# A hybrid attention layer on eight cores: the gates' projection in two groups of four pieces in place of four groups of two

## The chip, the cores and the metric

The kernel runs on all 8 cores of one Trainium2 chip. Each core runs the same program on its own data, and the cores don't talk to each other. The metric is the device time in microseconds (us) of the slowest core, lower is better. Engines are called PE (TensorE, matrix products and transposes), DVE (VectorE), ACT (ScalarE), POOL (GpSimd) and SP (SyncE, which issues most transfers).

## The reference

One layer, 512 positions, width 1024, float32. A shared input projection feeds dilated attention (A, 8 heads) and sparse attention (B, 8 heads), each result is multiplied by a SiLU gate, and an output projection and a layer norm close it.

```python
h = x * (1 + scl[:, None]) + shift[:, None]
qa, ka, va, za, qb, kvb, gb, zb = jnp.split(h @ w_in, IN_OFFSETS, axis=-1)
o_a = dilated_attention(heads(qa, H_A) * qscale, heads(ka, H_A), heads(va, H_A), rel_bias[:, :H_A].T)
...
o_b = nsa_attention(q_b, kc, vc, k_s, v_s, k_w, v_w, jax.nn.sigmoid(gb), tbl_b)
...
y = jnp.concatenate([o_a * jax.nn.silu(za), o_b * jax.nn.silu(zb)], axis=-1) @ w_out
return layer_norm(ALPHA * x + (1 + gate[:, None]) * y, ln_g, ln_b)
```

The change concerns `za` and `zb`, the columns of `h @ w_in` that feed the two SiLU gates.

## The kernel before

Each core makes keys and values of all 512 positions and the output of its own 64. Weights come as a stream of pieces of 128 x 1024 floats (`STREAM`), which SP loads in order into a ring of 15 buffers (`raw`); a load into a buffer waits until the piece that lay there has been used (`raw_free`). The order of work on each engine is written out by hand, and engines meet through semaphores only.

After the projections of keys, values and queries comes a loop of 13 rounds, `for i in range(NU)`, written once for each engine. A unit of it is one pair of attention heads; unit 12 (`cmp`) is the compressed branch of B. A unit passes through these steps:

- PE: `scores` (L1046, L1058, L1063), in every even round for the units of this round and the next. They wait for `lg_set`, that is until DVE has read the score banks of the units before.
- DVE: `logits` (L753, for unit 12 L744 to L747) adds the bias and finds the minimum, and sets `lg_set`.
- ACT: `exps` (L503, L500) takes the exponential.
- DVE: `normalise` (L772, then L774 or L776; L765 to L768 for unit 12) scales by the sum and sets `p_set`. In its order it stands one round later, behind the logits of the next unit.
- PE: `turn` (L1085) transposes the unit's weights into the one bank `T_BANK`, two rounds after its scores' round. Turn n waits for `p_set` n + 1, and, as there is one bank, for the evacuation of turn n - 1 (`evacuated`).
- `evac` copies the bank out after the turn: even units on ACT (L511), odd ones on DVE (L784). From round 7 on, DVE does it in round i for unit i - 2 behind `logits(i)` and `normalise(i - 1)`.
- PE: the values' products, `values_br` (L1102) for B and `values_a` (L1114) for A, behind groups of units.

Between these stand other pieces of work. On PE: `compress1` (L1138), `turn_hidden` (L1148), `compress2` (L1161, L1164) and the gates' projection `project_z(k)` for k = 0 to 7 (L994). On DVE: `gate_sums` (L800) for the vector that multiplies the output, `hidden` (L790), and `kc_lo` (L642), which waits for two copies of ACT (L599, L600).

`project_z(k)` multiplies the core's own 64 rows by piece k of the gates' weights and adds to the bank `Z_BANK`; the program gives it four products (two halves of 512 columns each, on two halves of the array), and the trace shows four matmuls of L994 for it. Only the last, k = 7, lets others go on: ACT copies the bank (L610), PE transposes it (L1008) after `values_a(0)` and `values_a(1)`, and DVE and ACT make the SiLU of it. The buffer of piece 0 is the only one of these eight that a later load (the last piece of the output weights) uses again.

After the loop PE does the last turns and values, the broadcast of the gate vector (L1241), the output projection (L1249), and DVE and ACT the norm (L859 to L878).

Of the kernel before, what the change touches and what calls it, by code (L numbers as in the profile page):

```python
# [34 lines left out]
KT = D // P  # L35
# [77 lines left out]
def build(nc, stream, xo_in, xres_in, cols_in, crow, bgate, gbw_in, w2_in, ln_g, ln_b, consts, rows, out):  # L113
    with ExitStack() as ctx:
# [107 lines left out]
        def bank(b, a=0, n=512):  # L222
            return ps[:, 512 * b + a:512 * b + a + n]
# [52 lines left out]
        def landed(eng, u):  # L276

            n = PLACE[u]
            eng.wait_ge(landing(n), 16 if n < EARLY else 16 * ((n - EARLY) // NRAW + 1))
            return slot(n)  # L280
# [70 lines left out]
        def evacuated(eng, n):  # L351
            eng.wait_ge(ev_act if evac_on_act(n) else ev_dve, evac_count(n))
# [529 lines left out]
        def _(pe):  # L882
# [108 lines left out]
            def own_rows(b, k, piece):  # L991

                for half in range(2):
                    ins = mm(bank(b)[OWN * half:OWN * half + OWN, :], HO[:, k, :], piece[:, 512 * half:512 * half + 512],  # L994
                             start=k == 0, stop=k == KT - 1)
                return ins
# [70 lines left out]
            def turn(n):  # L1067

                if n < 0:
                    return  # L1070
                pe.wait_ge(p_set, n + 1)
                if n == 0:

                    pe.wait_ge(qd_his, 2)
                    pe.wait_ge(qd_los, 1)
                if n >= 1:
                    evacuated(pe, n - 1)
                o = SEQ * (n % N_LG)
                if UNITS[n][0] == "cmp":
                    for r in range(R_B):  # L1080
                        ins = nc.tensor.transpose(bank(T_BANK, P * r, P)[0:CW, :], lg[:, o + CW * r:o + CW * r + CW],
                                                  ident[:, :])
                else:
                    for m in range(NT):
                        ins = nc.tensor.transpose(bank(T_BANK, P * m, P), lg[:, o + P * m:o + P * m + P], ident[:, :])  # L1085
                ins.then_inc(tr_done, 1)
# [4 lines left out]
            def values_br(br):  # L1091

                evacuated(pe, 4 * br + 2)
                evacuated(pe, 4 * br + 3)
                pe.wait_ge(v_ev, 2)
                if br == 0:

                    pe.wait_ge(hid_set, 1)
                for m in range(NT):
                    for g in range(2):  # L1100
                        o = P * br + HD * g
                        ins = mm(out_rows(OB_BANK, g, 0, 256), VB[:, m, o:o + HD],  # L1102
                                 PTB[:, br, m, g, :, :].rearrange("p r t -> p (r t)"), start=br == 0 and m == 0,
                                 stop=False, skip_group_check=True)
                ins.then_inc(pv_done, 1)
# [20 lines left out]
            def compress1(m):  # L1126

                piece = landed(pe, ("w1", m))
                v, c = m // 4, m % 4
                if c == 0:  # L1130
                    pe.wait_ge(bt_set, v + 1)
                if m == 0:

                    pe.wait_ge(gb_exp, 1)
                    pe.wait_ge(consts_set, 4)
                for k in range(4):
                    side = k % 2
                    ins = mm(bank(HID_BANK, CMP_HID * v, CMP_HID)[BW * side:BW * side + BW, :], BLK[:, v, 4 * c + k, :],  # L1138
                             piece[:, CMP_HID * k:CMP_HID * k + CMP_HID], start=m == 0 and k < 2, stop=c == 3 and k >= 2,
                             skip_group_check=True)  # L1140
                ins.then_inc(w1_used, 1)

            def turn_hidden():

                pe.wait_ge(hid_set, 1)
                pe.wait_ge(va_set, 2)
                for q in range(4):
                    ins = mm(bank(HT_BANK, BW * q, BW), hid_rows[:, P * q:P * q + P], fold[:, 0:BW],  # L1148
                             start=True, stop=True)
                ins.then_inc(ht_done, 1)  # L1150

            def compress2(v):
                if v == 0:
                    pe.wait_ge(hs_set, 1)
                    pe.wait_ge(w2_loaded, 16)

                    pe.wait_ge(va_set, NT)
                for g in range(2):
                    for j in range(2):
                        if v == 0:  # L1160
                            ins = mm(bank(C2_BANK, 0, CW)[HD * g:HD * g + HD, :], W2[:, 0, j, :], HS[:, 0, j, g, :],  # L1161
                                     start=j == 0, stop=j == 1)
                        else:
                            ins = mm(bank(C2_BANK, 64 + HD * g, HD)[0:CW, :], HS[:, 1, j, g, :], W2[:, 1, j, :],  # L1164
                                     start=j == 0, stop=j == 1)
                ins.then_inc(c2_done, 1)

            def project_va(j):

                n = VA[j // 2]  # L1170
                ready(n)
                o = 512 * (j % 2) if j > 1 else 0
                f = slice(o, o + 512)
                for t in range(NT):
                    if j == 1:

                        pe.wait_ge(*((ka_set, 1), (k_hi, 3), (k_hi, 4), (ka_set, 2))[t])
                    c = slice(P * t, P * t + P)
                    ins = three(bank(VA_BANK[t]), hhv[:, j, c], hlv[:, j, c], part(0, n)[:, f], part(1, n)[:, f],
                                j == 1, j == KT - 1)  # L1180
                    if j == KT - 1:
                        ins.then_inc(va_done, 1)
                if j % 2 and j < KT - 1:
                    ins.then_inc(w_used, 1)

            def project_z(k):
                if k == 0:

                    pe.wait_ge(va_set, 1)
                own_rows(Z_BANK, k, landed(pe, ("z", k))).then_inc(z_done if k == KT - 1 else plain_used, 1)  # L1190
# [3 lines left out]
            for i in range(NU):  # L1194
                if i % 2 == 0:
                    scores(i)
                if i < 5 and i % 2 == 0:
                    project_va(i + 2)
                    turn(i - 2)
                    project_va(i + 3)  # L1200
                elif i == 6:
                    compress1(5)
                    turn(i - 2)
                    compress1(6)
                elif i < 8:
                    turn(i - 2)
                    for m in {1: (0, 1), 3: (2, 3), 5: (4,), 7: (7,)}[i]:
                        compress1(m)
                elif i == 8:
                    turn(i - 2)  # L1210
                    values_br(0)
                elif i == 9:
                    turn(i - 2)
                    turn_hidden()
                    project_z(0)
                    project_z(1)
                elif i == 10:
                    turn(i - 2)
                    compress2(0)
                    compress2(1)  # L1220
                    values_br(1)
                    project_z(2)
                    project_z(3)
                else:
                    turn(i - 2)
                    project_z(2 * i - 18)
                    project_z(2 * i - 17)
            turn(NU - 2)
            values_a(0)
            values_a(1)  # L1230
# [158 lines left out]
```

## Time and profile before

| | us |
|---|---|
| median of 3 runs | 159.2 (159.02 to 159.47) |
| the profiled execution, its own time | 158.25 |
| its span on the slowest core, core 6 | 156.5 |
| spans of the eight cores | 154.6 to 156.5 |
| PE busy in it | 147.8 |
| DVE busy | 93.8 |
| ACT busy | 56.9 |

The span goes from the first to the last instruction of the core; the rest of the execution's own time lies around it. Busy time of PE counts matmuls, whose rows overlap by some hundredths to tenths of a microsecond since they are pipelined, so the length of a step on PE is read from the start of one row to the start of the next. All eight cores show the same order and nearly the same durations; their starts of round 9 differ by up to 1.8 us.

### The profile page before, as it was taken

How to read it: one execution, taken by the hardware profiler on the slowest of the kernel's cores; microseconds unless marked ns; L12 is line 12 of the kernel's file. 1: busy time of each engine (PE TensorE's matmuls, PEld its weight loads, DVE VectorE, ACT ScalarE, POOL GpSimd, SP SyncE). 2: the span in 40 equal slices, each digit the busy share in tenths (PEclk: the TensorE clock that was granted, in tenths of full speed). 3: DMA queues.
4: the chain of work that ended last, by engine and by line, in shares of the span. 5: the costliest groups of instructions: out<-in, count | busy, mean ns of one | idle time of the engine just before them, and what ended most of it. 6: DMA issues, size and time to landing. Idle time of an engine off the chain costs nothing.

```text
span 156.5 us, 2363 instructions; the slowest of 8 cores (154.6 to 156.5 us)
## 1 busy us (share of the span) xinstructions
PE 147.8 (94%) x896; PEld 105.3 (67%) x896; DVE 93.8 (60%) x172; ACT 56.9 (36%) x91; POOL 12.8 (8%) x22
## 2 busy tenths in 40 slices
PE   6999999999999999999999999999989999999930
PEld 4477887888888888884367776868645554485720
DVE  0065398988777667596052525639698966462083
ACT  3307256335632626700150652503249442245000
POOL 6100000000000000000400160291000000000000
PEclk9999999999999999999999999999999999999995
DMA  6799999999999999999986999999999999940001
GB/s 112 187 244 327 359 291 345 217 372 370 281 291 291 309 317 340 330 296 245 357 309 216 254 261 276 286 341 367 314 344 346 333 328 328 296 127 4 0 0 67
DMA packets 13363, 41.76 MB, mean 267 GB/s; under 512 B 1652, under 2 KB 2164, under 8 KB 13352
## 3 DMA queue, kind: packets, MB, share of 16 engines
q1 hardware_dynamic: 12596, 40.39, 82.5%
q10 hardware_dynamic: 756, 1.22, 3.8%
q8 instruction: 7, 0.11, 0.3%
q14 instruction: 4, 0.03, 0.1%
HBM read 41.31 MB, written 0.30 MB: 266 GB/s over the span
## 4 chain that ended last, share of the span: by engine, by line
PE 77%; DMA 11%; DVE 5%; issue 2%; SPq 1%; ACT 1%; POOL 0%; DVEq 0%; POOLq 0%
PE ps L924 19%; DMA raw<-in_stream 11%; PE ps L920 6%; PE ps L898 6%; PE ps L886 5%; PE ps L994 5%; PE ps L887 4%; PE ps L888 4%; PE ps L1085 4%; PE ps L1249 4%; PE ps L1138 3%; PE ps L1102 2%; PE ps L905 2%; PE ps L931 2%; PE ps L1063 2%
## 5 line engine op out<-in xcount | busy, mean ns | idle before, releaser
L503 ACT ACTIVATE lg<-lg,small 128x512 f32<-128x512 f32 x12 | 8.7, 721 | 21.9 <-DVE small L753 21.9
L489 ACT ACTIVATE w_hi<-raw 128x1024 fp32r<-128x1024 f32 (+2 forms) x11 | 11.1, 1009 | 14.5 <-DMA raw<-in_stream 14.3
L638 DVE TENSOR_TENSOR raw_lo<-raw,w_hi 128x1024 fp32r<-128x1024 f32 (+2 forms) x9 | 10.4, 1152 | 9.5 <-ACT w_hi L489 9.4
L994 PE MATMUL ps<-raw,ho 128*64 128x512 f32 x64 | 14.8, 599 | 0.0
L753 DVE CUSTOM_DVE_ANT_0 lg<-ps,tb 128x512 f32<-128x512 f32 x12 | 8.2, 687 | 10.5 <-PE ps L1063 6.7
L924 PE MATMUL ps<-h_lo,w_hi 128*128 128x512 f32 x48 | 13.4, 393 | 0.0
L924 PE MATMUL ps<-h_hi,w_hi 128*128 128x512 f32 x48 | 12.6, 393 | 0.0
L886 PE MATMUL ps<-w_hi,h_hi 128*128 128x512 f32 x28 | 11.5, 410 | 0.0
L887 PE MATMUL ps<-raw_lo,h_hi 128*128 128x512 f32 x28 | 11.0, 392 | 0.0
L888 PE MATMUL ps<-w_hi,h_lo 128*128 128x512 f32 x28 | 10.9, 391 | 0.0
L545 ACT ACTIVATE h_hi<-raw,small 128x512 fp32r<-128x512 f32 x6 | 4.9, 816 | 16.1 <-DVE small L649 16.1
L898 PE MATMUL ps<-ones 128*128 128x128 f32 x36 | 8.8, 434 | 1.4 <-POOL ones L439 1.4
L924 PE MATMUL ps<-h_hi,raw_lo 128*128 128x512 f32 x36 | 10.1, 393 | 0.0
L898 PEld LDWEIGHTS ps<-ones 128*128 128x128 f32 x36 | 7.9, 329 | 3.1 <-issue 1.7
L468 POOL COPY tb<-tb 32x2048 f32<-32x2048 f32 x2 | 3.8, 1886 | 71.9 <-DMA tb<-bias_rows 71.9
L924 PEld LDWEIGHTS ps<-h_lo,w_hi 128*128 128x128 f32 x48 | 8.6, 189 | 1.4
L924 PEld LDWEIGHTS ps<-h_hi,w_hi 128*128 128x128 f32 x48 | 8.5, 189 | 1.4
L649 DVE CUSTOM_DVE_ANT_0 raw<-raw,c_bc,cols 128x1024 f32<-128x1024 f32 x6 | 7.7, 1282 | 2.5 <-DMA raw<-in_stream 2.5
L1085 PEld LDWEIGHTS ps<-ident,lg 128*128 128x128 f32 x48 | 5.3, 140 | 5.7 <-issue 2.4
L994 PEld LDWEIGHTS ps<-raw,ho 128*64 128x64 f32 x64 | 4.2, 136 | 7.2 <-issue 7.0
L800 DVE SCALAR_TENSOR_TENSOR c_bc<-raw,cols,c_bc 128x1024 f32<-128x1024 f32 x7 | 9.0, 1279 | 0.1
L1085 PE MATMUL ps<-ident,lg 128*128 128x128 f32 x48 | 7.6, 281 | 0.7 <-ACT pt L511 0.7
(190 smaller groups left out, 268.6 us busy)
## 6 DMA issues: line engine op xcount, KB each, us to landing
raw<-in_stream SPq DMA_DIRECT2D x61, 512.0 KB, 12.7
raw<-in_stream SPq DMA_DIRECT2D x7, 256.0 KB, 17.2
before_kt<-in_stream SPq DMA_DIRECT2D x3, 512.0 KB, 8.4
tb<-in_stream SPq DMA_DIRECT2D x3, 512.0 KB, 13.6
tb<-bias_rows ACTq DMA_DIRECT2D x4, 272.0 KB, 10.4
raw<-in_stream SPq DMA_DIRECT2D x2, 448.0 KB, 11.7
before_kt<-in_stream SPq DMA_DIRECT2D x1, 384.0 KB, 10.1
before_kt<-in_stream SPq DMA_DIRECT2D x1, 256.0 KB, 8.8
```

Source lines behind the costliest of these rows:

```text
L489: nc.scalar.activation(part(0, n)[:, w], src[:, w], ACT.Copy).then_inc(hi_set, 1)
L503: nc.scalar.activation(v, v, ACT.Exp, bias=mn[:, n:n + 1], scale=-1.0, accum_out=den[:, n:n + 1]).then_inc(ex_set, 1)
L638: nc.vector.tensor_tensor(part(1, n)[:, w], src[:, w], part(0, n)[:, w].bitcast(F32), ALU.subtract)\
L800: nc.vector.scalar_tensor_tensor(out=gacc[:, :], in0=src, scalar=c_col[:, m:m + 1], in1=gacc[:, :], op0=ALU.mult, op1=ALU.add).then_inc(ga ...
L886: mm(dst, ah, bh, start=start, stop=False, skip_group_check=True)
L887: mm(dst, ah, bl, start=False, stop=False, skip_group_check=True)
L888: return mm(dst, al, bh, start=False, stop=stop, skip_group_check=True)
L898: mm(bank(WARM_BANK, 0, P), ones[:, :], ones[:, :], start=True, stop=True)
L920: ins = mm(bank(b, 256 * t, 256), h[:, k, o:o + P], w[:, 512:768], start=start and t == 0, stop=stop, skip_group_check=True)
L924: return mm(bank(b), w[:, o:o + P], h[:, k, :], start=start, stop=stop, skip_group_check=True)
L994: ins = mm(bank(b)[OWN * half:OWN * half + OWN, :], HO[:, k, :], piece[:, 512 * half:512 * half + 512], start=k == 0, stop=k == KT - 1)
L1085: ins = nc.tensor.transpose(bank(T_BANK, P * m, P), lg[:, o + P * m:o + P * m + P], ident[:, :])
```

## The change

PE's loop places `project_z` elsewhere. Round 9 does pieces 0 to 3 where it did 0 and 1, rounds 10 and 11 do none, and round 12 does 4 to 7 behind its turn, where it did 6 and 7.

```diff
                 elif i == 9:
                     turn(i - 2)
                     turn_hidden()
-                    project_z(0)
-                    project_z(1)
+                    for k in range(4):
+                        project_z(k)
                 elif i == 10:
                     turn(i - 2)
                     compress2(0)
                     compress2(1)
                     values_br(1)
-                    project_z(2)
-                    project_z(3)
+                elif i == 12:
+                    turn(i - 2)
+                    for k in range(4, KT):
+                        project_z(k)
                 else:
                     turn(i - 2)
-                    project_z(2 * i - 18)
-                    project_z(2 * i - 17)
```

What the change does to PE's order, at the end of round 9. L994 is the gates' projection, L1046 are scores 10; the semaphores `raw_in10` to `raw_in12` tell that a piece has landed.

```order
 L994 MATMUL ps<-raw,ho 64x512 [waits raw_in10]
 L994 MATMUL ps<-raw,ho 64x512
+L994 MATMUL ps<-raw,ho 64x512 [waits raw_in11]
+L994 MATMUL ps<-raw,ho 64x512
+L994 MATMUL ps<-raw,ho 64x512 [waits raw_in12]
+L994 MATMUL ps<-raw,ho 64x512
 L1046 MATMUL ps<-ka,qa 64x512 [waits k_hi,ka_set,qd_his,lg_set]
```

Pieces 2 and 3 now stand ahead of scores 10.

PE's order from the values of branch 1 (L1102, round 10) over turn 9 (L1085, round 11) to scores 12 (L1058, round 12).

```order
 L1102 MATMUL ps<-pt,vb 64x256 x7
-L994 MATMUL ps<-raw,ho 64x512 [waits raw_in11]
-L994 MATMUL ps<-raw,ho 64x512
-L994 MATMUL ps<-raw,ho 64x512 [waits raw_in12]
-L994 MATMUL ps<-raw,ho 64x512
-L1085 MATMUL ps<-ident,lg 128x128 [waits ev_act,p_set]
-L1085 MATMUL ps<-ident,lg 128x128 x3
-L994 MATMUL ps<-raw,ho 64x512 [waits raw_in13]
-L994 MATMUL ps<-raw,ho 64x512
-L994 MATMUL ps<-raw,ho 64x512 [waits raw_in14]
-L994 MATMUL ps<-raw,ho 64x512
+L1085 MATMUL ps<-ident,lg 128x128 [waits ev_act,p_set]
+L1085 MATMUL ps<-ident,lg 128x128 x3
 L1058 MATMUL ps<-kc_hi,q_hi 128x32 [waits kcl_set,lg_set]
```

Nothing is left between the values, turn 9 and scores 12. Pieces 4 and 5 now stand behind turn 10, ahead of 6 and 7.

DVE's order in rounds 11 and 12 is the same in both kernels: logits 11, the scaling for unit 10, evacuation 9, and the first of logits 12.

```order
L753 ISA lg,small<-ps,tb 128x512 [waits tr_done,qk_done]
L753 ISA small 128x1
L772 RECIPROCAL small<-small 128x1 [waits ex_set]
L774 TENSOR_SCALAR lg<-lg,small 128x512 [waits dve_step]
L784 COPY pt<-ps 128x4x2x64 [waits pv_done,tr_done]
L744 TENSOR_TENSOR lg<-ps,tc 128x128 [waits tc_set,tr_done,qk_done]
```

Nothing moved here; what moved is the time at which PE gives `tr_done` and `qk_done`.

## Rows read from the trace of the kernel before

**Rows 1.** The page: busy time of PE, and the chain that ended last.

```profile
PE 147.8 (94%) x896; PEld 105.3 (67%) x896; DVE 93.8 (60%) x172; ACT 56.9 (36%) x91; POOL 12.8 (8%) x22
...
PE 77%; DMA 11%; DVE 5%; issue 2%; SPq 1%; ACT 1%; POOL 0%; DVEq 0%; POOLq 0%
```

**Rows 2.** Timeline of PE, rounds 8 to 12: start us, us, instruction.

```profile
120.19 1.95 PE L1102 MATMUL ps<-pt,vb 128*64 128x256 f32 x16
122.06 0.66 PE L1085 MATMUL ps<-ident,lg 128*128 128x128 f32 x4
...
123.49 1.94 PE L994 MATMUL ps<-raw,ho 128*64 128x512 f32 x8
125.36 1.09 PE L1046 MATMUL ps<-ka,qa 64*64 64x512 f32 x8
...
127.89 1.95 PE L1102 MATMUL ps<-pt,vb 128*64 128x256 f32 x16
129.67 1.89 PE L994 MATMUL ps<-raw,ho 128*64 128x512 f32 x8
131.49 0.66 PE L1085 MATMUL ps<-ident,lg 128*128 128x128 f32 x4
132.07 1.94 PE L994 MATMUL ps<-raw,ho 128*64 128x512 f32 x8
133.94 0.40 PE L1058 MATMUL ps<-kc_hi,q_hi 64*128 64x32 f32 x4
...
134.72 0.66 PE L1085 MATMUL ps<-ident,lg 128*128 128x128 f32 x4
135.30 1.94 PE L994 MATMUL ps<-raw,ho 128*64 128x512 f32 x8
137.17 0.66 PE L1085 MATMUL ps<-ident,lg 128*128 128x128 f32 x4
```

**Rows 3.** Timeline of DVE, rounds 10 to 12; idle time before in brackets.

```profile
128.45 0.19 DVE L642 SCALAR_TENSOR_TENSOR kc_lo<-ps,kc_hi 128x32 fp32r<-128x32 f32 x1 [0.64 <-ACT vc L600]
128.56 1.28 DVE L800 SCALAR_TENSOR_TENSOR c_bc<-raw,cols,c_bc 128x1024 f32<-128x1024 f32 x1
129.76 0.69 DVE L753 CUSTOM_DVE_ANT_0 lg<-ps,tb 128x512 f32<-128x512 f32 x1
...
130.56 0.49 DVE L774 TENSOR_SCALAR lg<-lg,small 128x512 f32<-128x512 f32 x1
132.18 0.69 DVE L784 COPY pt<-ps 128x512 f32<-128x512 f32 x1 [1.13 <-PE ps L1085]
134.83 0.29 DVE L744 TENSOR_TENSOR lg<-ps,tc 128x128 f32<-128x128 f32 x1 [1.96 <-PE ps L1058]
...
135.88 0.49 DVE L774 TENSOR_SCALAR lg<-lg,small 128x512 f32<-128x512 f32 x1
```

**Rows 4.** Timeline of PE: the queries' projection, the same instructions in one group.

```profile
71.69 7.09 PE L994 MATMUL ps<-raw,ho 128*64 128x512 f32 x32
```

**Rows 5.** Chain in order of time: handoffs before a turn and before L1267.

```profile
116.80 0.14 issue
...
151.20 0.04 issue
```

**Rows 6.** Timeline of SP's loads, and times from issue to landing, 98 to 140 us.

```profile
104.28 1.44 SPq L399 DMA_DIRECT2D raw<-in_stream  x3
129.87 0.80 SPq L399 DMA_DIRECT2D raw<-in_stream  x2
DMA to landing us min/median/max: 5.4/9.4/12.8
```

**Rows 7.** Windows: length, busy of PE, PEld, DVE, ACT, POOL, then clock, DMA, GB/s.

```profile
115.00:117.00 2.00, 1.33 (x12) 0.59 (x11) 1.93 (x8) 1.49 (x4) 0.00 (x0) 1.00 0.96 315
139.00:140.00 1.00, 1.00 (x12) 0.75 (x13) 0.01 (x1) 0.47 (x1) 0.00 (x0) 1.00 0.09 23
149.00:152.00 3.00, 1.13 (x10) 0.58 (x6) 2.65 (x8) 0.00 (x0) 0.00 (x0) 1.00 0.00 0
```

## The prediction

> **What bounds the kernel now.** I read the views in this order. The page first: TensorE (PE) is busy for 94% of the 156.5 us span, and 77% of the chain that ended last lies on it [rows 1]. That alone doesn't say that a microsecond of PE work is a microsecond of time, so I then read PE's timeline over rounds 8 to 12, about 120 to 138 us [rows 2]. Each row there starts before the one ahead of it has quite ended, and none carries an idle time: PE runs without a gap, and every step begins as soon as the step ahead lets it. VectorE (DVE) in the same stretch [rows 3] waits for PE: its copy at L784 had been idle for 1.13 us and its logits at L744 for 1.96 us. So in rounds 10 to 12 PE is what the end depends on, and the other engines have slack. The question is whether that slack is still there when PE's work is put in another order. From round 12 on the path is PE again (turns, values, output projection), so what PE loses by the start of turn 11, at 137.17 us, is lost at the end.
>
> **What the change moves.** Eight pieces of the gates' projection, two per round in rounds 9 to 12, become four in round 9 and four in round 12. No instruction is added or taken away, and no other engine's order changes.
>
> First the price of a piece. A group of two takes 1.87 us from its start to the start of the next step (123.49 to 125.36, 132.07 to 133.94, 135.30 to 137.17), and the group in round 10 takes 1.82 (129.67 to 131.49) [rows 2]. The same instructions for the queries, 32 in a row, show 7.09 us [rows 4]; a group of 8 shows 1.94 where its step is 1.87, so 0.07 of a row is overlap, and the 32 step in 7.02, or 1.755 per 8. A group of two is therefore 1.755 of work and 0.115 of entering and leaving. The step ahead of round 10's group, the values of branch 1, takes 1.78 (127.89 to 129.67), where the same step ahead of a turn took 1.87 (120.19 to 122.06) [rows 2]. That group costs 1.82 less 0.09, 1.73 in all. I take 1.755 for two more pieces in a group; its bounds are 1.73 and 1.87.
>
> Without any wait the sum is: round 9 +1.755, round 10 -1.73, round 11 -1.87, round 12 +1.755, together -0.09 us. The Trainium skill (TensorEngine Tiling (Array Packing), Key Properties) says that changing the tiling mode drains TensorE. By that rule only round 11's group, which stands between modes of 128*128 and 64*128, saves an entry when it goes, and round 10's, which shares 128*64 with the step ahead, saves none. That agrees with 0.115 and with 1.73 below 1.755 in the rows.
>
> **Where a wait appears.** Two edits remove the filler between things that wait for DVE. I follow the steps one by one, from the unchanged start of round 9's group at 123.49.
>
> - Scores 10 (L1046) start at 123.49 + 1.87 + 1.755 = 127.115, where they started at 125.36: 1.755 later. What hangs on them moves with them, namely logits 10 and 11 on DVE, the exponentials, turn 8, the compression's second layer, the values of branch 1 and ScalarE's (ACT's) copies for kc_hi and vc, after which DVE makes kc_lo and the gate sum. DVE has no idle time between kc_lo at 128.45 and the end of its scaling at L774 [rows 3], so this whole stretch moves by 1.755 as one piece.
> - Turn 9 starts after the values: 127.89 + 1.755 + 1.87 = 131.515, nearly where it was (131.49).
> - Scores 12 (L1058) may start a turn later, 0.58 us (131.49 to 132.07), at 132.10. But they wait for logits 11 (L753), which ran to 129.76 + 0.69 = 130.45 [rows 3] and now run to 132.21. With a handoff of 0.06, one between the two of the next step, they start at 132.27: a first wait of about 0.17. They had 3.5 us of room before (130.45 to 133.94).
> - Turn 10 needs the transposed weights of round 9 out of the bank, which is DVE's copy of evacuation 9 (L784). Before, this copy waited for turn 9 and was done at 132.87, with 1.85 us left until turn 10 at 134.72. Now turn 9 is done at about 132.17, when DVE is still busy. The copy stands in DVE's queue behind the scaling of L774, which now ends at 130.56 + 0.49 + 1.755 = 132.805. From the rows a following copy starts some 0.09 before such an end, so at 132.715, and with 0.69 it ends at 133.405. Handoffs from a producer to PE are 0.14 (ACT's copy of an evacuation to a turn) and 0.04 (DVE's small result to PE) in the chain of waits [rows 5]. Here it is a copy like the first, from the engine of the second; I take the middle, 0.10, so turn 10 starts at 133.505. Scores 12 take 0.78 (133.94 to 134.72), so PE would have been free at 133.05: a second wait of 0.45.
> - Round 12's group starts 0.58 later, at 134.085, and takes 1.87 + 1.755. Turn 11 starts at 137.71, where it stood at 137.17: **+0.54 us**.
>
> As a sum: -0.09 of work, +0.17 of wait for logits 11 and +0.45 for evacuation 9 give +0.53; the 0.01 is rounding. Behind turn 10 nothing new is late. DVE's logits 12 can start when scores 12 are done, about 133.16, and DVE is free by about 133.35. The scaling for turn 11 (L774) was done 1.54 after logits 12 had started (134.83 to 135.88 + 0.49) [rows 3], so it is done at about 134.9, under the long group that lasts until 137.71. The gates' result is still read after turn 11, as before.
>
> **Transfers.** All pieces the change reads earlier must have landed. The order of SP's loads isn't changed; pieces 2 and 3 are the last two of the three loads issued from 104.28 to 105.72, and no landing of this stretch took over 12.8 us [rows 6], so they are there by 118.5, 6.9 us before the first of them is read (125.36). In the other direction, DVE's last gate sum frees the buffer of the last but one piece of the output weights. It now ends 1.755 later, so the loads of 129.87 [rows 6] go at 131.6, and with them those for the residual and the norm. The DMA share had fallen to 0.09 in 139 to 140 us [rows 7]; 1.8 later is 141, and the output projection that reads the last pieces starts only at 142.4 and comes to them some microseconds later. I cost this at nothing; if the cover were gone, it would be the part of 1.755 not hidden.
>
> **The rivals.** *A: as above*, +0.54. The handoff (0.04 to 0.14) moves it between +0.48 and +0.58, the price of two pieces adds from -0.05 to +0.23. Its own range is +0.43 to +0.81, with the middle by far the likeliest, since all cores run this stretch alike.
>
> *B: the waits aren't there*, because PE's transposes or DVE's copy can start earlier than these rows say. The order then costs only the work, -0.09 us, and the time is 159.1: not slower. It decides at evacuation 9: it must be done by 133.05, so 0.45 us of DVE's queue would have to vanish. For it speaks that DVE is idle for 0.64 us ahead of kc_lo [rows 3]; against it that this wait hangs on the second layer, which moves too.
>
> *C: the price of a moved group is nearer 1.87*, on both sides of the middle, so that scores 10 come 1.87 later and round 12 is 0.115 longer: +0.54 + 0.23 = +0.77, 160.0. The queries' row speaks against it.
>
> *D: PE's clock falls after the new waits*, and round 12's four pieces run at 1.2 in place of 2.4 GHz: 3.6 us more. The granted clock stayed at 1.00, the upper level, in 115 to 117 us, where PE stood idle for 0.67 of 2 us, and in 149 to 152 with more than half idle [rows 7]. No row with matmuls shows the lower level here, so the 3.6 is an estimate from the ratio of the two. The Trainium skill (TensorE: Matmul & The Clock Gate, A second HAM failure mode: psum-queue depth-cycling) tells of a kernel whose clock went up and down because of frequent short idle times between groups of matmuls. By that rule this case would end at about 163; the granted clock of this trace doesn't bear it out.
>
> *E: something hidden gains*, such as a handoff that gets shorter with long groups, and the end is over 0.5 us earlier. No row shows it.
>
> **How the numbers follow.** The profiled execution took 158.25 us against its span of 156.5, and the median of the runs is 159.2. The 0.54 is added to each: 158.8 for a like execution and 159.7 for the median. About 0.3%, 0.48 us, is what a measurement of this kernel can tell from no change, and the forecast of 0.34% stands just above it. Chances: A 0.76, B 0.11, C 0.08, D 0.02, E 0.03. A falls above the limit a little more often than below, 0.45 against 0.31; C and D are slower; B is the same, but for 0.01. So slower is 0.55, same 0.41 and faster 0.04. The range is 159.0 to 160.3: B at 159.1 and C at 160.0 are inside, with 0.3 for the spread of the runs (159.02 to 159.47).
>
> **What the profile after will show.** Scores 10 at 1.75 later than before; turn 9 within 0.1 of its old start; an idle time on PE of about 0.2 ahead of L1058 with DVE's L753 as releaser, and 0.4 to 0.5 ahead of the turn behind it, with DVE's L784; DVE's copy at L784 without the 1.13 of idle; groups of 16 at L994 stepping in 3.62 us; turn 11 some 0.54 later, and the same distance held to the end. I am wrong if PE has no gap in round 12 (B), if the groups step in 3.74 (C), or if PE or DVE waits for a load after 142 us.

## The result, and the profile after

Over 20 runs of each kernel, the kernel before has a median of 159.57 us and the changed one 160.57; the ratio is 1.0061, with a 95% interval of 1.0037 to 1.0086. Three of the 20 executions before took 176.8 to 178.5 us and none of the change's did; the ratio and its interval leave such executions out, and without them the median before is 159.47. In this comparison the changed kernel is slower by more than 0.3%. The forecast was slower too, at 159.7 us, with the waits in the right place; the measured median lies above its range of 159.0 to 160.3.

The profiled execution after took 159.78 us, with spans of 154.7 to 158.0 us. The chain of waits of its slowest core, core 6, in order of time, from scores 10 to the values of A (start us, us, what):

```profile
128.26 1.06 PE ps L1046 x8
...
129.35 0.69 DVE lg L753
...
130.08 0.77 ACT lg L503 x2
...
130.92 0.26 ACT vc L600
...
131.28 0.06 DVE kc_lo L642
...
131.39 0.06 DVE c_bc L800
131.45 1.14 issue
132.59 0.68 DVE lg L753
...
133.80 0.70 DVE pt L784
134.49 0.14 issue
134.63 0.63 PE ps L1085 x4
135.26 3.58 PE ps L994 x16
```

Before, PE had this stretch to itself [rows 2]. Now the chain leaves PE behind scores 10, goes through ACT's exponential and copies and DVE's `kc_lo`, gate sum, logits 11, scaling and copy of evacuation 9, and is back on PE only for turn 10, which starts 0.14 us after the copy's end. PE's timeline of the same core (idle time in brackets) answers to [rows 2]:

```profile
124.61 3.65 PE L994 MATMUL ps<-raw,ho 128*64 128x512 f32 x16
128.19 1.09 PE L1046 MATMUL ps<-ka,qa 64*64 64x512 f32 x8
...
132.60 0.66 PE L1085 MATMUL ps<-ident,lg 128*128 128x128 f32 x4
133.34 0.40 PE L1058 MATMUL ps<-kc_hi,q_hi 64*128 64x32 f32 x4
...
134.63 0.63 PE L1085 MATMUL ps<-ident,lg 128*128 128x128 f32 x4 [0.45 <-DVE pt L784]
135.19 3.65 PE L994 MATMUL ps<-raw,ho 128*64 128x512 f32 x16
138.77 0.66 PE L1085 MATMUL ps<-ident,lg 128*128 128x128 f32 x4
139.36 0.86 PE L1114 MATMUL ps<-pt,after_h 128*64 128x64 f32 x22
```

The idle time that wasn't there before stands ahead of turn 10, with DVE's copy as its releaser. Scores 12 start 0.74 after turn 9 in place of 0.58, the small first wait; the trace marks no idle time ahead of them. And DVE, which had been idle for 1.13 and 1.96 us here [rows 3], has no idle time ahead of L784 and L744 any more:

```profile
132.59 0.68 DVE L753 CUSTOM_DVE_ANT_0 lg<-ps,tb 128x512 f32<-128x512 f32 x1
...
133.39 0.49 DVE L774 TENSOR_SCALAR lg<-lg,small 128x512 f32<-128x512 f32 x1
133.80 0.69 DVE L784 COPY pt<-ps 128x512 f32<-128x512 f32 x1
134.40 0.28 DVE L744 TENSOR_TENSOR lg<-ps,tc 128x128 f32<-128x128 f32 x1
```

The start of round 9 differs by up to 3.4 us between the cores of one execution after, so whole times are a poor ruler for half a microsecond: the time is that of the slowest core, and where a core stands at round 9 varies more than that. The ruler for what follows is **the stage**, from the start of the first gates' piece (L994, round 9) to the start of the values of A (L1114). Before it is 14.27 us (123.49 to 137.76 on core 6), and 14.26 or 14.27 on all eight cores. After it is 14.75 (124.61 to 139.36), and within 0.02 of that on all eight: **+0.48 us**. What follows the stage is as long as before on six cores. On cores 2 and 3 it isn't. The windows of core 3 and then of core 0 after (length, busy of PE, PEld, DVE, ACT, POOL, then granted clock, DMA share, GB/s):

```profile
133.00:136.00 3.00, 3.00 (x16) 0.86 (x12) 2.28 (x6) 0.56 (x2) 0.00 (x0) 1.00 1.12 329
137.00:152.00 15.00, 13.82 (x144) 8.64 (x140) 4.44 (x11) 3.29 (x5) 0.00 (x0) 0.81 0.10 29
```

```profile
137.00:152.00 15.00, 13.20 (x154) 9.00 (x152) 5.41 (x13) 3.84 (x6) 0.00 (x0) 1.00 0.18 44
```

Cores 2 and 3, neighbours, fell to a granted clock of 0.81 near 137 us and stayed there until their PE had done its work, near 153 us. Cores 0 and 1, of the same die, stayed at 1.00. On core 3 the way from the first gates' piece to L1267 took 30.49 us, where the undisturbed cores took 28.24, 2.2 us more. These two weren't the slowest cores of this execution, but in 13 of the change's 20 executions (this one is among them) pairs of neighbouring cores have a mean clock of 0.965 to 0.973 over the span, and in 11 of the 13 the slowest core is one of a pair. The median of the 13 is 160.69 us and that of the other seven 160.18.

### The profile page after: what moved, and what is told of

The parts are those of the page before. It is cut to its first block, busy times and chain, and to the rows that moved or that the text cites. A ratio compares the mean times of both kernels' runs of the same rounds, so it can differ in the third digit from the quotient of the medians.

```text
span 158.0 us, 2363 instructions; the slowest of 8 cores (154.7 to 158.0 us)
## 1 busy us (share of the span) xinstructions
PE 146.3 (93%) x896; PEld 103.4 (65%) x896; DVE 93.8 (59%) x172; ACT 57.1 (36%) x91; POOL 12.8 (8%) x22
## 4 chain that ended last, share of the span: by engine, by line
PE 55%; DMA 24%; DVE 8%; SPq 5%; issue 4%; ACT 3%; DVEq 0%; ACTq 0%
DMA raw<-in_stream 24%; PE ps L924 13%; PE ps L920 5%; SPq L399 5%; PE ps L886 5%; PE ps L994 5%; PE ps L888 4%; PE ps L887 4%; PE ps L1249 4%; PE ps L1085 3%; PE ps L1138 3%; PE ps L1063 2%; DVE after_h L825 2%; PE ps L1114 1%; PE ps L1046 1%
## 5 line engine op out<-in xcount | busy, mean ns | idle before, releaser
L994 PE MATMUL ps<-raw,ho 128*64 128x512 f32 x64 | 14.4, 597 | 0.0
L994 PEld LDWEIGHTS ps<-raw,ho 128*64 128x64 f32 x64 | 4.3, 136 | 8.0 <-issue 7.9
L1085 PEld LDWEIGHTS ps<-ident,lg 128*128 128x128 f32 x48 | 5.3, 140 | 5.7 <-issue 4.1
L898 PE MATMUL ps<-ones 128*128 128x128 f32 x36 | 7.5, 384 | 1.4 <-POOL ones L439 1.4
L898 PEld LDWEIGHTS ps<-ones 128*128 128x128 f32 x36 | 6.7, 283 | 3.0 <-issue 1.5
L1085 PE MATMUL ps<-ident,lg 128*128 128x128 f32 x48 | 7.6, 280 | 1.1 <-ACT pt L511 0.7
```

Of the source, the lines that this page charges most:

```text
L898: mm(bank(WARM_BANK, 0, P), ones[:, :], ones[:, :], start=True, stop=True)
```

## The experiments

The theory (**Q**) is the forecast's: what PE loses is what DVE's queue still holds in front of evacuation 9, and it is lost only where both fillers are gone. Its rivals: long groups cost in themselves (**L**), all of the loss comes from moving pieces 2 and 3 ahead of scores 10 (**P**), or the clock falls because of the change (**C**). The runs were made on four further chips, each time beside the kernel before.

**The change again** (`after_again`, no edit).

> The change as it is, beside the kernel before on the same chip. The stage from the start of the first gates' piece (L994, round 9) to the start of the values of A (L1114) was 14.27 us before and 14.75 after on every core, +0.48. Theory Q (DVE's queue): the same 14.75 and idle of 0.44 ahead of turn 10, and a ratio of 1.003 from this stage alone. Rival C (clock): on top of that, pairs of cores fall to a granted clock of 0.81 towards the end in more executions than of the kernel before, and the ratio is 1.005 or more. By Q alone such pairs are as frequent with both kernels.

Measured: the stage is 14.75 us on every core, with 0.44 ahead of turn 10. The ratio is 0.9967 (0.9925 to 1.0010), so the stage's 0.48 us don't show in whole times here. No pair has a mean clock of 0.965 to 0.973, in 12 executions of the change or 35 of the kernel before. But the clock of pairs did fall, and for longer: one execution of the change and five of the kernel before have two neighbouring cores, once all four of a die, with a mean clock of 0.83 over the whole span and spans of 172 to 175 us, where the other cores have 153 to 158.

**Only the first half** (`first_half`), against the kernel before.

```diff
                 elif i == 9:
...
-                    project_z(0)
-                    project_z(1)
+                    for k in range(4):
+                        project_z(k)
                 elif i == 10:
...
-                    project_z(2)
-                    project_z(3)
```

> Only the first half of the change: pieces 0 to 3 in round 9, none in round 10, 4 and 5 in round 11 and 6 and 7 in round 12 as before. Theory Q (a wait for DVE's copy of evacuation 9 and for logits 11 appears only where both fillers are gone): scores 12 start 10.48 after the first piece, DVE's copy is done at 9.92, so no wait; stage 14.30 us against 14.27 before, ratio 1.000. Rival L (the cost comes with each long group, whatever stands behind it): half of the 0.48, 14.5 us. Rival P (all of the loss is in moving pieces 2 and 3 ahead of scores 10): 14.75.

Measured: 14.27 us on every core, nothing lost. The ratio is 0.9953 (0.9909 to 0.9997); I read no gain from it, as the stage is unchanged and the mean span (table below) differs by less than its noise. PE and DVE of its slowest core:

```profile
131.59 1.94 PE L994 MATMUL ps<-raw,ho 128*64 128x512 f32 x8
133.45 0.40 PE L1058 MATMUL ps<-kc_hi,q_hi 64*128 64x32 f32 x4
...
134.23 0.66 PE L1085 MATMUL ps<-ident,lg 128*128 128x128 f32 x4
```

```profile
131.79 0.49 DVE L774 TENSOR_SCALAR lg<-lg,small 128x512 f32<-128x512 f32 x1
132.19 0.68 DVE L784 COPY pt<-ps 128x512 f32<-128x512 f32 x1
```

DVE is as late as with the change, behind scores 10 by the same 1.7 us, and its copy follows the scaling without idle time. But it is done at 132.87, and PE, with round 11's group in between, asks for it at 134.23. P falls, and so does L for this half.

**Only the second half** (`second_half`), against the kernel before.

```diff
+                elif i == 12:
+                    turn(i - 2)
+                    for k in range(4, KT):
+                        project_z(k)
                 else:
                     turn(i - 2)
-                    project_z(2 * i - 18)
-                    project_z(2 * i - 17)
```

> Only the second half of the change: two pieces in rounds 9 and 10 as before, none in round 11, four in round 12. Theory Q: DVE is on its old schedule, copies evacuation 9 right behind turn 9 and is done 9.38 after the first piece, when PE is done with scores 12 at 9.36; a wait of 0.1 for the handoff takes what the saved group entry (0.115) gives, stage 14.28 us, ratio 1.000. Rival L: 14.5 us. Rival P: 14.27 less 0.1.

Measured: 14.25 or 14.26 us on every core; ratio 0.9997 (0.9937 to 1.0056). Neither half costs anything; together they cost 0.48. That is what a slack of two parts does, each of which is enough alone, and what no cost by group or by piece can do.

**The change with DVE's last gate sum later** (`gate_later`, and once more as `gate_later_again`). Here and in the next edit PE's order is that of the change to the last instruction.

```diff
-                for m in {2: (0,), 3: (1,), 4: (2, 3), 7: (4,), 8: (5,), 9: (6,), 10: (7,)}.get(i, ()):
+                for m in {2: (0,), 3: (1,), 4: (2, 3), 7: (4,), 8: (5,), 9: (6,), 11: (7,)}.get(i, ()):
```

> The change, but DVE's last gate sum (L800, 1.28 us) stands behind evacuation 9 in round 11 in place of ahead of logits 11. PE's order is that of the change. Theory Q: logits 11 are done 1.2 earlier, scores 12 don't wait, the copy of evacuation 9 starts right behind turn 9, and PE's idle of 0.44 ahead of turn 10 falls to 0.1 or less: stage 14.29 us, 0.46 less than with the change; the ratio to the kernel before is 1.000. Rival L: 14.75, since the groups are as long. Rival C: if falls of the clock to 0.81 come from the waits, they are as frequent as with the kernel before; if from the groups of four pieces, as frequent as with the change.

> The change with DVE's last gate sum behind evacuation 9, once more. Theory Q: stage 14.25 us, the median span of undisturbed cores within 0.3 us of the kernel before and about 0.5 below the change. Rival C, if pairs at 0.81 show on this chip and come from PE's waits in round 12: fewer than with the change, since the waits are gone.

Measured: 14.25 or 14.26 us on every core both times, 0.49 or 0.50 less than with the change. Ratios 0.9970 (0.9924 to 1.0016) and 0.9992 (0.9957 to 1.0028). PE and DVE of its slowest core in the first of the two runs:

```profile
131.72 0.40 PE L1058 MATMUL ps<-kc_hi,q_hi 64*128 64x32 f32 x4
...
132.67 0.63 PE L1085 MATMUL ps<-ident,lg 128*128 128x128 f32 x4
```

```profile
131.83 0.69 DVE L784 COPY pt<-ps 128x512 f32<-128x512 f32 x1 [0.57 <-PE ps L1085]
132.44 1.27 DVE L800 SCALAR_TENSOR_TENSOR c_bc<-raw,cols,c_bc 128x1024 f32<-128x1024 f32 x1
```

DVE waits for turn 9 again, and turn 10 starts 0.95 after scores 12, of which 0.78 are their step and 0.17 the wait for the copy and its handoff. One instruction of 1.2 us out of DVE's way takes the whole loss back, with the long groups in place. L falls. On rival C the two runs say less: no pair at 0.965 to 0.973 shows on their two chips with any kernel. On the first of them pairs at 0.82 to 0.83 show in six of 14 executions with the later gate sum, against one of 12 with the change, so such falls don't need the change's waits of round 12.

**A larger dose of the same** (`dose_after`): one more gate sum ahead of logits 11, moved there from round 9.

```diff
-                for m in {2: (0,), 3: (1,), 4: (2, 3), 7: (4,), 8: (5,), 9: (6,), 10: (7,)}.get(i, ()):
+                for m in {2: (0,), 3: (1,), 4: (2, 3), 7: (4,), 8: (5,), 10: (6, 7)}.get(i, ()):
```

> The change, and the last but one of DVE's gate sums (L800, a step of 1.20 us) is moved from round 9, where DVE was idle behind it, to round 10, ahead of logits 11. Nothing on PE differs from the change. Theory Q (what PE loses is what DVE's queue holds ahead of evacuation 9): the whole 1.20 comes on top, stage from the first gates' piece to the values of A 15.95 us against 14.75, the idle ahead of L1058 grows to about 1.3. Rival: the waits of the change have another cause, and the stage stays at 14.75.

Measured: 16.16 us on three cores, 17.6 to 17.9 on the other five; ratio 1.0188 (1.0141 to 1.0234), from four executions. On the three the added 1.41 is the dose: the two gate sums in a row take 2.60 us up to logits 11 where one takes 1.20, so the second costs 1.40 and not the 1.20 that I had put down. On the other five something was added that I hadn't expected. PE's timeline of core 6, one of the five:

```profile
133.22 0.40 PE L1058 MATMUL ps<-kc_hi,q_hi 64*128 64x32 f32 x4 [1.49 <-DVE small L753]
...
134.51 0.63 PE L1085 MATMUL ps<-ident,lg 128*128 128x128 f32 x4 [0.44 <-DVE pt L784]
135.06 5.35 PE L994 MATMUL ps<-raw,ho 128*64 128x512 f32 x16
```

and of core 7, one of the three:

```profile
132.43 0.40 PE L1058 MATMUL ps<-kc_hi,q_hi 64*128 64x32 f32 x4 [1.49 <-DVE small L753]
...
133.72 0.63 PE L1085 MATMUL ps<-ident,lg 128*128 128x128 f32 x4 [0.44 <-DVE pt L784]
134.28 3.65 PE L994 MATMUL ps<-raw,ho 128*64 128x512 f32 x16
```

The idle times are the same to the hundredth, but the group behind them takes 5.35 us on one and 3.65 on the other. The windows of core 6 and then of core 7:

```profile
136.00:139.00 3.00, 3.00 (x10) 0.94 (x8) 1.75 (x4) 0.03 (x1) 0.00 (x0) 0.50 1.00 261
```

```profile
136.00:139.00 3.00, 3.00 (x32) 1.40 (x30) 1.51 (x2) 0.60 (x1) 0.00 (x0) 1.00 1.01 287
```

The clock fell to 0.50, the lower level, for most of the group, behind idle times of 1.49 and 0.44 us; on core 0 it fell already behind the first of them, ahead of turn 10. That is rival D of the prediction, at a dose the change itself doesn't reach, and for 1.4 to 1.7 us a core in place of 3.6. The change's own waits, 0.16 and an idle time of 0.45, were never followed by 0.50 in the stage, on any core of its five profiles.

**The same dose in the kernel before** (`dose_before`, the same edit).

> The kernel before with the same move of one gate sum. Theory Q: its 1.20 us fit into the slack that the fillers on PE give (DVE waited 1.13 for turn 9, and the scaling ends at 132.25 where turn 9 is done at 132.14), so the stage stays at 14.27 us. Rival: any work put on DVE in round 10 costs there too, 15.4.

Measured: 14.27 us on every core. On its slowest core DVE's copy starts 0.08 before the end of its scaling, as with the change, but PE doesn't wait for it:

```profile
132.51 0.49 DVE L774 TENSOR_SCALAR lg<-lg,small 128x512 f32<-128x512 f32 x1
132.92 0.68 DVE L784 COPY pt<-ps 128x512 f32<-128x512 f32 x1
```

The scaling for unit 10 is so late now that turn 9, done near 132.7, no longer holds the copy, and still PE asks for it only at 135.26. The dose of 1.4 us fits behind the fillers. The ratio is 1.0055 (1.0014 to 1.0095), with a stage and a tail that equal the kernel before's in the profile. I don't read a cost of this edit from it, since the mean span (table below) is only 0.14 us over the kernel before's, which is within its noise.

**A version that packs better** (`packed`, and once more as `packed_again`). Against the change:

```diff
                     turn_hidden()
-                    for k in range(4):
-                        project_z(k)
...
                     values_br(1)
+                    for k in range(6):
+                        project_z(k)
                 elif i == 12:
                     turn(i - 2)
-                    for k in range(4, KT):
+                    for k in range(6, KT):
                         project_z(k)
```

> Pieces 0 to 5 behind the values of branch 1 in round 10, 6 and 7 behind turn 10 in round 12, none in rounds 9 and 11. Stage here from the start of L1148 (round 9) to the start of the values of A, 15.20 us before. By the step measured in the change, 1.71 for two more pieces in a group, a group of six in the same array mode as the values ahead costs 1.73 + 2 x 1.715 = 5.16, and the two behind turn 10 cost 1.87: 7.03 in place of 7.34. Against this a handoff of 0.1 ahead of turn 10. Theory Q: DVE keeps its slack, as the long group stands ahead of turn 9 and not of scores 10, and the stage is 14.95 to 15.0 us, 0.2 less than before. Rival L (long groups cost in themselves): 15.4 or more.

> Pieces 0 to 5 in round 10 behind the values, 6 and 7 in round 12, once more, as the version that may beat both. Theory Q: the stage from L1148 to the values of A is 15.04 us again against 15.20 before and 15.68 with the change, so the time is 0.1% under the kernel before, which these rounds can't tell from no change, and 0.4% under the change.

Measured: 15.03 or 15.04 us from L1148 to the values of A on every core, against 15.20 before and 15.68 with the change. PE of the slowest core in the first of the two runs:

```profile
125.55 1.95 PE L1102 MATMUL ps<-pt,vb 128*64 128x256 f32 x16
127.33 5.32 PE L994 MATMUL ps<-raw,ho 128*64 128x512 f32 x24
132.58 0.66 PE L1085 MATMUL ps<-ident,lg 128*128 128x128 f32 x4
```

The group of six takes 5.25 and shortens the step ahead by 0.09: 5.16, as worked out. In the stage this is the best version of all. In whole times it can't be told from the kernel before: 0.9998 (0.9962 to 1.0034) and 0.9968 (0.9932 to 1.0004).

**The change three times more**, for the clock.

> The change again beside the kernel before, for the granted clock and the spans of undisturbed cores. Theory Q: stage 14.75 us, the median span of undisturbed cores 0.5 over that of the kernel before. Rival C: pairs of cores near the end at 0.81 (a mean of 0.96 to 0.97 over the span) in clearly more executions than of the kernel before on the same chip. If both kernels show them alike, they belong to the chip and not to the change.

> The change once more, on whatever chip comes, for one open point: in the first comparison 13 of 20 executions of the change had pairs of neighbouring cores with a mean granted clock of 0.965 to 0.973, which a profile shows as 0.81 over the last 20 us. Rival C (the change brings them): some here too, and fewer with the kernel before. If there are none, or as many with both kernels, they belong to the chip. Theory Q: stage from the first gates' piece to the values of A 14.75 us.

> The change once more, for the same open point as the run before it: whether pairs of neighbouring cores at a mean granted clock of 0.965 to 0.973 come with the change or with the chip. Rival C: some with the change and fewer with the kernel before. Theory Q: none, or as many with both; stage 14.75 us.

Measured: 14.75 us each time, ratios 1.0024 (0.9985 to 1.0062), 1.0036 (0.9995 to 1.0076) and 1.0023 (0.9988 to 1.0058). With `after_again` that makes 48 executions of the change on four chips and 110 of the kernel before beside them. None has a pair at 0.965 to 0.973. Pairs or dies at a mean of 0.82 to 0.83 show in three of the 48 and in 11 of the 110; in two of those 11 the other pair of the die has 0.91, by this mean a fall that began later. A mean of 0.83 at the level of 0.81 is a fall over most of the span, so by this estimate it began long before round 9, up to which the two kernels are the same.

Since whole times are the slowest of eight cores that enter this stage up to 4.7 us apart, the mean span over all cores with a mean clock of 0.98 or more says more (us, 79 to 260 cores each). The 95% interval of a difference, worked out with each execution's mean taken as one value, is 0.20 to 0.26 either way:

| kernel | this | before beside it | difference |
|---|---|---|---|
| the change, four times | 155.32, 155.22, 155.47, 155.38 | 154.79, 154.86, 154.97, 154.75 | +0.53, +0.36, +0.50, +0.63 |
| first half | 154.68 | 154.79 | -0.11 |
| second half | 154.70 | 154.79 | -0.09 |
| gate sum later, twice | 154.84, 154.96 | 154.79, 154.97 | +0.05, -0.01 |
| same dose in the kernel before | 155.00 | 154.86 | +0.14 |
| packed, twice | 154.75, 154.69 | 154.86, 154.75 | -0.11, -0.06 |

The change's four differences have a mean of 0.50, and each is clear of zero by its interval; the stage says 0.48. None of the other seven is clear of zero.

## Why the prediction was right and where it was wrong

**What moves.** Right. Scores 10 came 3.58 after the first piece in place of 1.87, so 1.71 later (forecast 1.755), and turn 9 fell back to its old place, 7.99 after the first piece as against 8.00.

**The first wait.** Right: scores 12 start 8.73 after the first piece, the forecast's 132.27 is 8.78.

**The second wait.** Right in place and releaser, and near in size: from start to start it is 0.51 (1.29 from scores 12 to turn 10 in place of 0.78), where the forecast had 0.45; the 0.45 that the trace prints is the idle time alone. That the forecast's turn 10, 10.015 after the first piece, meets the measured one, 10.02, is luck, as two errors cancel. The handoff from DVE's copy to a turn is 0.14, the upper bound, not my middle of 0.10; and DVE's whole stretch came some 0.04 earlier, because of the next term.

**The price of two more pieces.** The mechanism was right and the size off: a group of four steps in 3.58 us, so the second two cost 1.71 and not 1.755, a little under my lower bound of 1.73. The error is in the working: the 7.02 us of the queries' 32 [rows 4] hold one entering and leaving too, and I divided it among the pieces. Three more groups of 8 cost 7.02 - 1.87 = 5.15, or 1.717 each, which leaves 0.15 for entering and leaving. The rows had the right price before any run. Measured, the sum is -0.18 of work (twice 1.71, less 1.73 and 1.87), +0.16 and +0.51 of waits, and a turn of 0.56 in place of 0.58 behind the wait: +0.47, where the stage says +0.48 and the forecast was +0.54.

**What stays covered.** Right. From the values of A to the output projection PE takes 4.67 or 4.68 us before and in the later runs of the change, and nothing waits for a load there; the later loads of the residual, the norm and the last pieces were hidden.

**The number.** Here it failed, and the step that failed is "The 0.54 is added to each", with rival D as the only case for the clock. First, the median of three runs that it was added to, 159.2, isn't the level of the comparison: over 20 runs the kernel before has 159.57, 0.37 us more than I started from. Secondly, of the 1.00 us between the two medians the stage explains 0.48. I had thought of the clock only as something that PE's waits might bring down, to the lower level, and gave it 0.02. What came is another fall, on pairs of neighbouring cores, in 13 of the 20 executions by their mean clocks; the one profile shows it as 0.81 from 137 us on. Without the 13 the median is 160.18, and 160.18 less the stage's 0.48 is 159.70, near the 159.57 of the kernel before. By their size the 13 can account for 0.39 of the 0.52 that the stage leaves. That they do is not shown: this takes such executions out on one side only, as the clocks before aren't known. The range went 0.6 us above the forecast: it had room for either of the two alone, but not for both.

**What stays open.** Whether the kernel before has such pairs as often on the chip of the first comparison. The granted clocks of its 20 runs there aren't known; its one profile has none. Three of the 20 took over 176 us, as only executions with fallen pairs do in the later records, so the clock probably fell with the kernel before on that chip too, but in another pattern. The late falls don't come with every execution of the change, since 48 of it on four chips show none, and falls of pairs as such come with both kernels. That the late ones hit both kernels alike on the first chip is not shown, and with it how much of the 1.0061 belongs to the change beyond the 0.3% of its stage. On the other chips the ratios are 0.9967, 1.0024, 1.0036 and 1.0023, and no interval there excludes no change.

The Trainium skill (TensorE: Matmul & The Clock Gate, Seeing it yourself) tells of a peak-current limiter that takes the clock to 13/16 with several dense cores on a die. 13/16 is the 0.81 of these rows. By its account the whole die goes; in this trace cores 2 and 3 went and cores 0 and 1 of the same die stayed at 1.00, so if it is that limiter, it went by a pair here.

## What to carry to other kernels

Filler work on the engine that sets the end also buys time for the engines it waits for next, so before gathering it into one place, follow each wait behind the gaps to its producer's queue: here 1.4 us of more work in that queue cost nothing with the filler spread out, and its full length with it gathered, on the cores whose clock held. Two slacks that each suffice hide the cost of either half of an edit, so test the halves and the whole. Where cores enter a stage microseconds apart, half a microsecond is measured in the stage of the trace, core by core, and not in the slowest core's time.

## What the runs showed of the hardware that I had not expected

- The granted clock can fall to 0.81 on two neighbouring cores while others of their die stay at 1.00; in the profile it lasts from about 137 us to the end of PE's work and costs 2.2 us on each. In all 39 recorded executions in which more than one core has a mean clock of 0.973 or less, such cores come in pairs (0 and 1, 2 and 3, 4 and 5, 6 and 7).
- Idle times of 1.49 and 0.44 us on PE, with 0.8 us of small products between them, were followed by a clock of 0.50 on five of eight cores, and the same idle times by 1.00 on the other three; the fall made a group of 3.65 us one of 5.35. On one of the five it came before the second idle time was over. Waits of 0.16 and 0.45 were followed by none, on the 40 cores of five profiles.
- Two dependent gate sums back to back on DVE step by 1.40 us, where one with another instruction behind it steps by 1.20.
- A copy out of PSUM by DVE releases a turn after 0.14 us, the same as a copy by ACT (0.14 in [rows 5]).
